# A mixing and expert layer on one core: the first tile's V gathers all ahead of the second tile's U gathers

## The chip, the cores and the metric

The kernel runs on 1 core of a Trainium2 chip. The metric is the device time of one execution in microseconds. Before the change three timed runs gave 3563.52, 3569.82 and 3569.83; the median is 3569.82. The profiled execution, from which all rows below come, took 3557.49.

## The reference, cut to what matters

One layer over 1024 tokens of width 1024, all in float32:

```
h    = layer_norm(x)
mix  = w_out . concat(window_attention(...), gated_delta_rule(...))     # "mixing"
h    = layer_norm(ALPHA * h + mix)
q    = h @ w_query                                    # 8 heads x 2 halves x 128
scores = q . sub_keys; top 16 of each half; top 16 of the 16 x 16 sums  # "top-k"
u    = expert_u[expert]        # 128 rows of 1024 per token, gathered
act  = gelu(u . h) * softmax(best)
ffn  = sum_k act[k] * expert_v[expert[k]]             # 128 more rows per token
out  = layer_norm(ALPHA * h + ffn)
```

The gated delta rule carries a state from one block of tokens to the next, so the mixing of tile t + 1 follows that of tile t. Each token picks 128 of 16384 experts, so 2 x 128 rows of 4 KB are read per token: 1.07 GB in all.

## The kernel before, in words

The tokens are worked in T = 8 tiles of 128. For each tile there are three kinds of work.

**Pieces.** Mixing and routing of a tile are cut into NPIECE = 50 numbered pieces, each with a part on TensorE, ScalarE and VectorE that hand over by semaphores: 0 to 22 are mixing up to the normalised rows h1 (5 to 9 are levels of a block inverse: two groups of small matmuls with a copy between, then a subtraction and a mask; 10 ends attention and lets the SP queue load the output weights; 11 to 14 are the state; 15, 18 and 19 multiply by w_out; 20 to 22 are the layer norm; TensorE's part of 22 transposes h1). Pieces 23 to 30 are the eight routes on TensorE (scores of all keys, lines 1122 to 1133), 31 to 36 the first top-k on VectorE, 37 to 47 the second one, 48 and 49 hand indices and gates on. Piece 49 on VectorE sends `g_tile`, for which GpSimd's queue waits in `next_slots` before it copies a tile's indices (line 974). Pieces 3, 18 and 19 have no part on VectorE.

**U gathers and dots.** GpSimd issues one indirect DMA per expert slot (`u_row`, line 944): 128 rows of 4 KB, 512 KB, into one of 8 buffers of U. VectorE makes a dot product of each (`dot`, line 2074) and sets a pair of buffers free. 128 dots are 64 halves of two.

**V gathers and weighted steps.** After all dots of a tile, gelu and gates, the V rows are gathered per token (`v_row`, line 952, into 8 buffers of V; or `v_wide`, lines 964 and 969, that takes turns of 8 buffers in V and 8 in U). TensorE adds four tokens' gathers in one weighted step (`weighted`, line 1326). Steps 0 to 31 make a tile.

Which piece stands behind which half of which engine is written out by hand in tables (lines 49 to 92), one for each engine; each engine runs its own list in order and only waits for semaphores. Halves 64 and up are the weighted steps of a stage without dots: half 64 + 2s and the next stand behind step s. The order is:

1. The front: layer norm, projections, the first tile's pieces.
2. The first tile's 128 dots, beside the second tile's pieces 0 to 30 and the folding of the query weights.
3. The "V stage": the first tile's V gathers 0 to 63 (`v_wide`), 16 weighted steps; beside them the second tile's pieces 31 to 49 and the third tile's 0 to 6 (EARLY_MIX).
4. The "U stage": 128 U gathers of the second tile and, after each two, one V gather of the first (64 to 127); 128 dots; a weighted step at every second slot; pieces 7 to 36 of the third tile in halves 1 to 31 (LATE_MIX), its pieces 37 to 49 in halves 33 to 61 (FIRST_TAIL), and the fourth tile's 0 to 22 and 31 to 36 in halves 31 to 63 (NEXT_MIX). The routes of NEXT_MIX_PE are at halves 59 to 62.
5. A loop over the next tiles: a tile's 128 U gathers and the former tile's 128 V gathers in turns of four, with the pieces of the next two tiles (TAIL, MIX). Then the last two tiles and the last tile's V gathers.

All tables are module-level names. The three lines at the centre of stage 4's second half are 81, 84 and 85:

```
NEXT_MIX = phase(list(range(23)) + list(range(31, 37)),
                 [31, 33, 34, 35, ..., 56, 57, 61, 61, 63, 63, 63, 63])
NEXT_MIX_PE = tensor_phase(NEXT_MIX, **route_phase(59, 2))
FIRST_TAIL = phase(range(37, 50), [33, 34, 38, 40, 42, 44, 46, 48, 50, 52, 54, 60, 61])
```

`phase(numbers, halves)` is a dict from piece to half; `tensor_phase` rounds the mixing pieces up to even halves and adds the routes.

Of the kernel before, what the change touches and what calls it, by code (L numbers as in the profile page):

```python
# [42 lines left out]
HEADS_UP = 31  # L43
NPIECE = 50
USEG = 32
VSEG = 16


VECTOR_AT = [0, 2, 5, 8, 11, 14, 17, 19, 21, 23, 25, 27, 30, 31, 34, 36, 38, 40, 42, 43, 46, 48, 50] + [52] * 8 + [
    64, 65, 66, 67, 68, 69, 70, 72, 73, 74, 75, 76, 77, 78, 79, 80, 81, 82, 83]  # L50
TENSOR_AT = [0, 2, 5, 8, 11, 14, 17, 19, 21, 23, 25, 27, 30, 31, 33, 36, 39, 40, 42, 43, 46, 48, 50,
             51, 52, 53, 54, 55, 56, 57, 58] + VECTOR_AT[31:49] + [88]
SCALAR_AT = [1, 2, 6, 8, 11, 14, 17, 19, 21, 23, 25, 27, 30, 31, 34, 37, 38, 40, 42, 43, 46, 48, 50] + VECTOR_AT[23:]

TENSOR_AT[35], TENSOR_AT[48], TENSOR_AT[49], SCALAR_AT[39] = 70, 88, 89, 76


def phase(numbers, halves):

    return dict(zip(numbers, halves))  # L60


def tensor_phase(vector, **more):

    at = {n: half + half % 2 for n, half in vector.items() if n < 23}
    at.update({int(n[1:]): half for n, half in more.items()})
    return at


def route_phase(first, per_half):  # L70

    return {f"n{23 + i}": first + i // per_half for i in range(8)}


EARLY_MIX = phase(range(7), [69, 71, 76, 79, 79, 84, 85])
EARLY_MIX_PE = phase(range(7), [70, 70, 82, 84, 90, 92, 94])
EARLY_MIX_ACT = phase(range(7), [70, 72, 83, 84, 90, 92, 94])
LATE_MIX = phase(list(range(7, 23)) + list(range(31, 37)),
# [92 lines left out]
def build(nc, consts, x, ln_in_g, ln_in_b, w_in, conv_w, a_sinks, b_a_log, b_dt_bias, b_norm_w, w_out,  # L171
# [5 lines left out]
    with ctx:  # L177
# [681 lines left out]
        def u_arrived(t, c):  # L859

            if isinstance(t, int) and t == 0:
                return 16 * (c // NU) + 16
            return (t * 16 + 4 + c // NU) * 16 + 16

        def v_arrived(t, c):

            if isinstance(t, int) and t == 0:
                return 32 * (4 + (c - 64) // NV) + 32
            return (t * 16 - 4 + c // NV) * 32 + 32

        def wide_arrived(t, c):

            if c % 16 < 8:
                return 32 * (108 * (t > 0) + c // 16) + 32
            return 16 * ((132 if t > 0 else 16) + c // 16) + 16

        with nc.Block() as block:
            @block.sync
# [60 lines left out]
            def _(pool):  # L939
                def u_row(e, c):  # L940
                    if c % 2 == 0:
                        pool.wait_ge(g_ufree[c // 2 % (NU // 2)], 1)
                        pool.sem_inc(g_ufree[c // 2 % (NU // 2)], -1)
                    pool.indirect_dma_start(U[:, c % NU, :], None, expert_u[0],  # L944
                                            rows(ap=eidx[:, e, c:c + 1], axis=0)).then_inc(g_u[c % NU], 16)

                def v_row(e, c):
                    if c % 4 == 0:
                        pool.wait_ge(g_vfree[c // 4 % 2], 1)
                        pool.sem_inc(g_vfree[c // 4 % 2], -1)  # L950
                    token = c % 4 * NSTEP + c // 4
                    pool.indirect_dma_start(V[:, c % NV, :], None, expert_v[0],  # L952
                                            rows(ap=eidxT[:, e, token:token + 1], axis=0)).then_inc(g_v[c % NV // 2], 16)
# [34 lines left out]
                pool.wait_ge(s_folded, 1)  # L988
                pool.sem_inc(s_folded, -1)
                nc.gpsimd.memset(Zb, 0.0).then_inc(g_zero, 1)  # L990
                for c in range(P // 2):
                    v_wide(0, c)
                next_slots(1)
                next_tokens(1)
                for q in range(P // 2):
                    u_row(1, 2 * q)
                    u_row(1, 2 * q + 1)
                    v_row(0, P // 2 + q)
                with pool.Fori(0, T // 2 - 1):
                    for e in range(2):  # L1000
                        next_slots(e)
# [11 lines left out]
            def _(pe):  # L1013
# [337 lines left out]
                def at(table, half, t):  # L1351
                    for n in pieces(table, half):
                        piece(n, t)
# [41 lines left out]
                        pe.sem_inc(g_vfree[1], 1)  # L1395
                        pe.sem_inc(s_folded, 2)
                seed()
                for s in range(VSEG):
                    weighted(0, s, True)
                    for half in (2 * (USEG + s), 2 * (USEG + s) + 1):  # L1400
                        at(TENSOR_AT, half, 1)
                        at(EARLY_MIX_PE, half, 2)
                for s in range(USEG):
                    for half in (2 * s, 2 * s + 1):
                        at(LATE_MIX_PE, half, 2)
                        at(FIRST_TAIL_PE, half, 2)
                        at(NEXT_MIX_PE, half, 3)
                    if s % 2:
                        weighted(0, NSTEP // 2 + s // 2)
                with pe.Fori(0, T - 4) as t:  # L1410
                    segment(t + 2, 2)
                segment(T - 2, 1)
# [10 lines left out]
            def _(act):  # L1423
# [113 lines left out]
                def rows_ahead():  # L1537
                    nc.scalar.copy(hx, h1n[:, :]).then_inc(b_hx, 1)
                    act.wait_ge(b_hx, 1)
                    act.sem_inc(b_h1n_free, 1)  # L1540
# [10 lines left out]
                def fill(q):  # L1551

                    act.wait_ge(g_zfree, 1)
                    act.sem_inc(g_zfree, -1)  # L1554
                    nc.scalar.copy(z_columns[:, q % 2, :, :, 0], columns[:, q, :, :]).then_inc(g_zb[q % 2], 1)  # L1555
# [36 lines left out]
                def at(table, half, t):  # L1592
                    for n in pieces(table, half):
                        piece(n, t)
# [47 lines left out]
                act.wait_ge(g_zero, 1)  # L1642
                act.sem_inc(g_zero, -1)
                weights(False)
                for s in range(VSEG):
                    if s in (4, 8, 12):
                        fill(1 + s // 4)
                    for half in (2 * (USEG + s), 2 * (USEG + s) + 1):
                        at(SCALAR_AT, half, 1)
                        at(EARLY_MIX_ACT, half, 2)  # L1650
                for s in range(USEG):
                    for half in (2 * s, 2 * s + 1):
                        at(LATE_MIX_PE, half, 2)
                        if LATE_MIX_PE[22] == half:
                            rows_ahead()
                        at(FIRST_TAIL, half, 2)
                        at(NEXT_MIX_PE, half, 3)
                    if s in (1, 9, 17):
                        fill(5 + s // 8)
                with act.Fori(0, T - 4) as t:  # L1660
                    segment(t + 2, 2)
                segment(T - 2, 1)
# [17 lines left out]
            def _(dve):  # L1680
# [445 lines left out]
                def at(table, half, t):  # L2126
                    for n in pieces(table, half):
                        piece(n, t)
# [49 lines left out]
                scale_gates()  # L2178
                seeded()
                next_rows(h1n[:, :], b_h1n_free)  # L2180
                for half in range(2 * USEG, 2 * (USEG + VSEG)):
                    at(VECTOR_AT, half, 1)
                    at(EARLY_MIX, half, 2)
                next_gates()
                for half in range(2 * USEG):
                    dot(1, 2 * half)
                    dot(1, 2 * half + 1)
                    at(LATE_MIX, half, 2)
                    at(FIRST_TAIL, half, 2)
                    at(NEXT_MIX, half, 3)  # L2190
                with dve.Fori(0, T - 4) as t:
# [34 lines left out]
```

## Time and profile before

| | us |
|---|---|
| median of the timed runs | 3569.8 |
| the profiled execution | 3557.5 |
| its span, first to last instruction | 3555.7 |
| VectorE busy | 2129.1 (60%) |
| TensorE matmul busy | 2133.0 (60%) |
| GpSimd busy (issues gathers) | 2186.9 (62%) |
| DMA, gather queue | 1073.87 MB, 78.4% of 16 engines' span |

The page shows the span in 40 equal slices, of 88.9 us each. In its lines a digit is a busy share in tenths; DMA is the share of the 16 DMA engines, and GB/s what they moved. The timeline of an engine lists instructions by start, duration, engine, line and operands; in brackets stands how long the engine was idle before one, and what ended that. A releaser with a q (DVEq, PEq, POOLq) is the engine's own queue: it stood at a semaphore wait in that line.

### The profile page before, as it was taken

How to read it: one execution, taken by the hardware profiler on the slowest of the kernel's cores; microseconds unless marked ns; L12 is line 12 of the kernel's file. 1: busy time of each engine (PE TensorE's matmuls, PEld its weight loads, DVE VectorE, ACT ScalarE, POOL GpSimd, SP SyncE). 2: the span in 40 equal slices, each digit the busy share in tenths (PEclk: the TensorE clock that was granted, in tenths of full speed). 3: DMA queues.
4: the chain of work that ended last, by engine and by line, in shares of the span. 5: the costliest groups of instructions: out<-in, count | busy, mean ns of one | idle time of the engine just before them, and what ended most of it. 6: DMA issues, size and time to landing. Idle time of an engine off the chain costs nothing. (4 is left out here: it accounts for less than half of the span.)

```text
span 3555.7 us, 32715 instructions
## 1 busy us (share of the span) xinstructions
PE 2133.0 (60%) x9905; PEld 1065.0 (30%) x9905; DVE 2129.1 (60%) x4910; ACT 380.0 (11%) x697; POOL 2186.9 (62%) x2079
## 2 busy tenths in 40 slices
PE   6899967576756746564656466646574333333354
PEld 4665746324324323221412142214221000100011
DVE  3343277776676787567856785678567654544400
ACT  2231123111010010001100110011000000000000
POOL 1000025775653667777777777777777777777775
PEclk9999989777676777775877677857785555566578
DMA  8514247997975989999999999999999999999998
GB/s 274 164 57 119 61 147 256 362 346 294 370 279 198 340 318 373 406 406 395 371 407 405 389 366 408 403 391 376 406 409 403 386 383 400 387 409 409 392 402 338
DMA packets 400092, 1191.67 MB, mean 335 GB/s; under 512 B 54737, under 2 KB 122658, under 8 KB 397986
## 3 DMA queue, kind: packets, MB, share of 16 engines
q0 software_dynamic: 294912, 1073.87, 78.4%
q1 hardware_dynamic: 39970, 75.68, 5.9%
q10 hardware_dynamic: 65024, 39.89, 3.9%
q8 instruction: 86, 1.41, 0.2%
q14 instruction: 100, 0.82, 0.1%
HBM read 1168.29 MB, written 21.00 MB: 334 GB/s over the span
## 5 line engine op out<-in xcount | busy, mean ns | idle before, releaser
L2074 DVE CUSTOM_DVE_ANT_0 U<-U,h1c 128x1024 f32<-128x1024 f32 x940 | 1133.6, 1226 | 656.0 <-DMA U<-in_expert_u,eidx 602.8
L944 POOL DMA_INDIRECT U<-in_expert_u,eidx x1024 | 1100.4, 1075 | 490.3 <-issue 278.7
L1326 PE MATMUL bank<-V,ZH 128*32 128x512 f32 x3712 | 728.0, 926 | 1012.0 <-DMA V<-in_expert_v,eidxT 989.9
L952 POOL DMA_INDIRECT V<-in_expert_v,eidxT x832 | 881.4, 1059 | 286.2 <-issue 225.5
L1326 PEld LDWEIGHTS bank<-V,ZH 128*32 128x32 f32 x3712 | 145.6, 146 | 1486.8 <-issue 1486.7
L301 PE MATMUL bank<-V,U 128*128 128x387 f32 (+2 forms) x1056 | 316.3, 459 | 11.2 <-PEq L299 11.1
L974 POOL COPY eidx<-eidx_n 128x128 uint32<-128x128 uint32 x8 | 3.2, 402 | 443.0 <-POOLq L973 443.0
L301 PEld LDWEIGHTS bank<-V,U 128*128 128x128 f32 x1056 | 201.5, 193 | 116.3 <-issue 19.7
L1131 PE MATMUL bank<-wq,arena 128*128 128x512 f32 x400 | 188.7, 620 | 8.9 <-PEq L1254 8.9
L1084 PE MATMUL bank<-arena 128*128 128x512 f32 x224 | 118.9, 676 | 27.5 <-PEq L1090 14.0
L363 DVE SCALAR_TENSOR_TENSOR U<-bank,U 128x384 f32<-128x384 f32 (+3 forms) x108 | 61.8, 572 | 117.6 <-DVEq L358 107.0
L2074 DVE CUSTOM_DVE_ANT_0 U<-U,ZH 128x1024 f32<-128x1024 f32 x84 | 100.4, 1224 | 38.1 <-DMA U<-in_expert_u,eidx 32.5
L1555 ACT COPY ZH<-actT 128x16 f32<-128x16 f32 x64 | 13.3, 221 | 1016.5 <-ACTq L1554 1016.5
L1770 DVE BATCH_NORM_STATS2 stb<-pre 128x6 f32<-128x512 f32 x32 | 20.6, 684 | 167.5 <-DVEq L2084 166.3
L964 POOL DMA_INDIRECT V<-in_expert_v,eidxT x96 | 93.2, 971 | 38.8 <-issue 23.9
L969 POOL DMA_INDIRECT U<-in_expert_v,eidxT x96 | 93.2, 971 | 35.5 <-issue 25.4
L1131 PEld LDWEIGHTS bank<-wq,arena 128*128 128x128 f32 x400 | 76.8, 198 | 113.2 <-issue 113.2
L1326 PE MATMUL bank<-U,ZH 128*32 128x512 f32 x384 | 60.2, 756 | 47.0 <-DMA U<-in_expert_v,eidxT 47.0
L2074 DVE DVE_READ_ACCUMULATOR2_ANT dots<- 128x1 f32 x1024 | 84.3, 82 | 0.0
L1032 PE MATMUL bank<-raw 128*128 128x128 f32 x256 | 60.0, 322 | 35.4 <-PEq L1029 35.4
L1101 PEld LDWEIGHTS bank<-lnr,C 32*128 32x128 f32 x512 | 74.8, 230 | 20.0 <-issue 20.0
L1101 PE MATMUL bank<-lnr,C 32*128 32x128 f32 x512 | 79.0, 322 | 0.8 <-PEq L1349 0.8
(298 smaller groups left out, 2590.5 us busy)
## 6 DMA issues: line engine op xcount, KB each, us to landing
arena<-in_w_out SPq DMA_DIRECT2D x56, 512.0 KB, 6.9
U<-in_w_in ACTq DMA_DIRECT2D x36, 512.0 KB, 3.9
U<-in_expert_u,eidx POOLq DMA_INDIRECT x1024, 6.8
V<-in_expert_v,eidxT POOLq DMA_INDIRECT x928, 6.8
raw<-proj_dram SPq DMA_DIRECT2D x8, 1344.0 KB, 24.6
wq<-in_w_query SPq DMA_DIRECT2D x4, 2048.0 KB, 15.6
proj_dram<-U ACTq DMA_DIRECT2D x42, 192.0 KB, 1.9
arena<-w_dram SPq DMA_DIRECT2D x6, 1024.0 KB, 8.0
```

Source lines behind the costliest of these rows:

```text
L301: last = nc.tensor.matmul(unit_ps[v % 2][:, 0:past + n], wbuf[:, load % 4, k, :], hT[:, k, lo - past:lo + n], start=k == 0, stop=k == KD - 1)
L363: nc.vector.scalar_tensor_tensor(y, ps, cw[:, i:i + 1], y, ALU.mult, ALU.add).then_inc(s_dve, 1)
L944: pool.indirect_dma_start(U[:, c % NU, :], None, expert_u[0], rows(ap=eidx[:, e, c:c + 1], axis=0)).then_inc(g_u[c % NU], 16)
L952: pool.indirect_dma_start(V[:, c % NV, :], None, expert_v[0], rows(ap=eidxT[:, e, token:token + 1], axis=0)).then_inc(g_v[c % NV // 2], 16)
L964: pool.indirect_dma_start(V[:, c % 16, :], None, expert_v[0], index).then_inc(g_v[c % 16 // 2], 16)
L969: pool.indirect_dma_start(U[:, c % 16 - 8, :], None, expert_v[0], index).then_inc(g_u[c % 16 - 8], 16)
L1032: nc.tensor.matmul(g[1][:, h * P:(h + 1) * P], XT[:, h, :], Pm[:, h, :], start=True, stop=True)
L1084: return nc.tensor.matmul(b0[:, 512 * n:512 * n + 512], yT[:, k, :], w[:, 512 * n:512 * n + 512], start=k == 0, stop=k == KD - 2)
L1101: last = nc.tensor.matmul(banks[1 + i][:, c * P:(c + 1) * P], ident[0:4 * KD, j:j + 1].to_broadcast([4 * KD, P]), lnr[:, :], start=True, s ...
L1131: last = nc.tensor.matmul(o, h1T[:, k, :], w[:, 512 * group:512 * group + 512], start=k == 0, stop=k == KD - 1)
L1326: last = nc.tensor.matmul(acc_ps[NSTEP * j:NSTEP * j + NSTEP, 512 * n:512 * n + 512], Zb[:, at - i:at - i + NSTEP], buf[j][:, 512 * n:512 ...
L2074: ins = nc.vector.tensor_tensor_reduce(out=U[:, c % NU, :], in0=U[:, c % NU, :], in1=rows, scale=1.0, scalar=0.0, op0=ALU.mult, op1=ALU.ad ...
```

## The change

The constant VSEG is gone. GpSimd gathers all 128 V rows of the first tile in wide form ahead of the second tile's index copies, and then the 128 U rows of the second tile alone. TensorE's weighted steps 0 to 31 of the first tile all stand in the V stage, with the pieces of TENSOR_AT (second tile) and FIRST_MIX_PE (third tile, 0 to 30) behind them; ScalarE and VectorE follow with FIRST_MIX_ACT and FIRST_MIX. The U stage has no weighted steps, and calls FIRST_TOP where it called LATE_MIX. `fill` of the columns and `rows_ahead` move with them, and the thresholds of the semaphores are counted anew. The tables NEXT_MIX, NEXT_MIX_PE, FIRST_TAIL and FIRST_TAIL_PE get new lines above the ones shown before, which the diff doesn't touch.

```diff
--- before.py
+++ after.py
@@ -43,16 +43,15 @@
 HEADS_UP = 31
 NPIECE = 50
 USEG = 32
-VSEG = 16
 
 
 VECTOR_AT = [0, 2, 5, 8, 11, 14, 17, 19, 21, 23, 25, 27, 30, 31, 34, 36, 38, 40, 42, 43, 46, 48, 50] + [52] * 8 + [
-    64, 65, 66, 67, 68, 69, 70, 72, 73, 74, 75, 76, 77, 78, 79, 80, 81, 82, 83]
+    64, 65, 66, 67, 68, 69, 71, 73, 74, 76, 77, 79, 81, 83, 85, 87, 89, 90, 91]
 TENSOR_AT = [0, 2, 5, 8, 11, 14, 17, 19, 21, 23, 25, 27, 30, 31, 33, 36, 39, 40, 42, 43, 46, 48, 50,
-             51, 52, 53, 54, 55, 56, 57, 58] + VECTOR_AT[31:49] + [88]
+             51, 52, 53, 54, 55, 56, 57, 58] + VECTOR_AT[31:]
 SCALAR_AT = [1, 2, 6, 8, 11, 14, 17, 19, 21, 23, 25, 27, 30, 31, 34, 37, 38, 40, 42, 43, 46, 48, 50] + VECTOR_AT[23:]
 
-TENSOR_AT[35], TENSOR_AT[48], TENSOR_AT[49], SCALAR_AT[39] = 70, 88, 89, 76
+TENSOR_AT[35], TENSOR_AT[48], TENSOR_AT[49], SCALAR_AT[39] = 70, 98, 100, 79
 
 
 def phase(numbers, halves):
@@ -72,7 +71,22 @@
     return {f"n{23 + i}": first + i // per_half for i in range(8)}
 
 
-EARLY_MIX = phase(range(7), [69, 71, 76, 79, 79, 84, 85])
+FIRST_MIX = phase([0, 1, 2, 4, 5, 6, 7, 8, 9, 10, 11, 12, 13, 14, 15, 16, 17, 20, 21, 22],
+                  [70, 72, 75, 78, 80, 82, 84, 86, 88, 92, 93, 94, 95, 96, 97, 98, 99, 100, 101, 102])
+FIRST_MIX_PE = phase([0, 2, 3, 4, 5, 6, 7, 8, 9, 10, 11, 12, 13, 15, 16, 18, 19, 20, 22] + list(range(23, 31)),
+                     [70, 80, 82, 86, 88, 90, 92, 94, 96, 100, 102, 104, 106, 108, 110, 112, 114, 114, 120,
+                      121, 121, 122, 122, 123, 123, 124, 124])
+FIRST_MIX_ACT = phase([0, 1, 2, 5, 6, 7, 8, 9, 10, 14, 15, 20, 21, 22],
+                      [70, 75, 80, 88, 90, 92, 94, 96, 100, 107, 109, 116, 118, 120])
+FIRST_TOP = phase(range(31, 37), range(6))
+FIRST_TOP_PE = {35: 6}
+FIRST_TAIL = phase(range(37, 50), [7, 9, 12, 14, 18, 20, 24, 26, 30, 32, 35, 50, 52])
+FIRST_TAIL_PE = {48: 49, 49: 54}
+NEXT_MIX = phase(list(range(23)) + list(range(31, 37)),
+                 [6, 8, 10, 11, 13, 15, 17, 19, 21, 23, 25, 27, 29, 31, 33, 34, 36, 38, 39, 39, 42, 44, 46,
+                  50, 51, 53, 55, 57, 59])
+NEXT_MIX_PE = tensor_phase(NEXT_MIX, **route_phase(48, 2))
+MIX = phase(range(7), [69, 71, 76, 79, 79, 84, 85])
 EARLY_MIX_PE = phase(range(7), [70, 70, 82, 84, 90, 92, 94])
 EARLY_MIX_ACT = phase(range(7), [70, 72, 83, 84, 90, 92, 94])
 LATE_MIX = phase(list(range(7, 23)) + list(range(31, 37)),
@@ -860,19 +874,17 @@
 
             if isinstance(t, int) and t == 0:
                 return 16 * (c // NU) + 16
-            return (t * 16 + 4 + c // NU) * 16 + 16
+            return (t * 16 + 8 + c // NU) * 16 + 16
 
         def v_arrived(t, c):
 
-            if isinstance(t, int) and t == 0:
-                return 32 * (4 + (c - 64) // NV) + 32
-            return (t * 16 - 4 + c // NV) * 32 + 32
+            return (t * 16 - 8 + c // NV) * 32 + 32
 
         def wide_arrived(t, c):
 
             if c % 16 < 8:
-                return 32 * (108 * (t > 0) + c // 16) + 32
-            return 16 * ((132 if t > 0 else 16) + c // 16) + 16
+                return 32 * (104 * (t > 0) + c // 16) + 32
+            return 16 * ((136 if t > 0 else 16) + c // 16) + 16
 
         with nc.Block() as block:
             @block.sync
@@ -988,14 +1000,12 @@
                 pool.wait_ge(s_folded, 1)
                 pool.sem_inc(s_folded, -1)
                 nc.gpsimd.memset(Zb, 0.0).then_inc(g_zero, 1)
-                for c in range(P // 2):
+                for c in range(P):
                     v_wide(0, c)
                 next_slots(1)
                 next_tokens(1)
-                for q in range(P // 2):
-                    u_row(1, 2 * q)
-                    u_row(1, 2 * q + 1)
-                    v_row(0, P // 2 + q)
+                for c in range(SLOTS):
+                    u_row(1, c)
                 with pool.Fori(0, T // 2 - 1):
                     for e in range(2):
                         next_slots(e)
@@ -1395,18 +1405,15 @@
                         pe.sem_inc(g_vfree[1], 1)
                         pe.sem_inc(s_folded, 2)
                 seed()
-                for s in range(VSEG):
+                for s in range(NSTEP):
                     weighted(0, s, True)
                     for half in (2 * (USEG + s), 2 * (USEG + s) + 1):
                         at(TENSOR_AT, half, 1)
-                        at(EARLY_MIX_PE, half, 2)
-                for s in range(USEG):
-                    for half in (2 * s, 2 * s + 1):
-                        at(LATE_MIX_PE, half, 2)
-                        at(FIRST_TAIL_PE, half, 2)
-                        at(NEXT_MIX_PE, half, 3)
-                    if s % 2:
-                        weighted(0, NSTEP // 2 + s // 2)
+                        at(FIRST_MIX_PE, half, 2)
+                for half in range(2 * USEG):
+                    at(FIRST_TOP_PE, half, 2)
+                    at(FIRST_TAIL_PE, half, 2)
+                    at(NEXT_MIX_PE, half, 3)
                 with pe.Fori(0, T - 4) as t:
                     segment(t + 2, 2)
                 segment(T - 2, 1)
@@ -1642,21 +1649,16 @@
                 act.wait_ge(g_zero, 1)
                 act.sem_inc(g_zero, -1)
                 weights(False)
-                for s in range(VSEG):
-                    if s in (4, 8, 12):
+                for s in range(NSTEP):
+                    if 4 <= s <= 24 and s % 4 == 0:
                         fill(1 + s // 4)
                     for half in (2 * (USEG + s), 2 * (USEG + s) + 1):
                         at(SCALAR_AT, half, 1)
-                        at(EARLY_MIX_ACT, half, 2)
-                for s in range(USEG):
-                    for half in (2 * s, 2 * s + 1):
-                        at(LATE_MIX_PE, half, 2)
-                        if LATE_MIX_PE[22] == half:
-                            rows_ahead()
-                        at(FIRST_TAIL, half, 2)
-                        at(NEXT_MIX_PE, half, 3)
-                    if s in (1, 9, 17):
-                        fill(5 + s // 8)
+                        at(FIRST_MIX_ACT, half, 2)
+                rows_ahead()
+                for half in range(2 * USEG):
+                    at(FIRST_TAIL, half, 2)
+                    at(NEXT_MIX_PE, half, 3)
                 with act.Fori(0, T - 4) as t:
                     segment(t + 2, 2)
                 segment(T - 2, 1)
@@ -2178,14 +2180,14 @@
                 scale_gates()
                 seeded()
                 next_rows(h1n[:, :], b_h1n_free)
-                for half in range(2 * USEG, 2 * (USEG + VSEG)):
+                for half in range(2 * USEG, 2 * (USEG + NSTEP)):
                     at(VECTOR_AT, half, 1)
-                    at(EARLY_MIX, half, 2)
+                    at(FIRST_MIX, half, 2)
                 next_gates()
                 for half in range(2 * USEG):
                     dot(1, 2 * half)
                     dot(1, 2 * half + 1)
-                    at(LATE_MIX, half, 2)
+                    at(FIRST_TOP, half, 2)
                     at(FIRST_TAIL, half, 2)
                     at(NEXT_MIX, half, 3)
                 with dve.Fori(0, T - 4) as t:
```

## Rows read from the trace of the kernel before

**Rows 1.** The page, the span in 40 slices: GB/s that the DMA engines moved.
```profile
GB/s 274 164 57 119 61 147 256 362 346 294 370 279 198 340 318 373 406 406 395 371 407 405 389 366 408 403 391 376 406 409 403 386 383 400 387 409 409 392 402 338
```

**Rows 2.** Timeline of DVE: half 31 of the U stage, and the loop's first dot.
```profile
1023.26 1.22 DVE L2074 CUSTOM_DVE_ANT_0 U<-U,h1c 128x1024 f32<-128x1024 f32 x1
...
1024.40 0.69 DVE L1809 TENSOR_TENSOR arena<-C,gates 128x512 f32<-128x512 f32 x1
...
1261.97 1.23 DVE L2074 CUSTOM_DVE_ANT_0 U<-U,ZH 128x1024 f32<-128x1024 f32 x1 [0.41 <-DVEq L2134]
```

**Rows 3.** Timeline of POOL: the index copy of the second tile and its first U gather.
```profile
838.38 0.29 POOL L974 COPY eidx<-eidx_n 128x128 uint32<-128x128 uint32 x1 [4.92 <-POOLq L973]
...
848.03 0.96 POOL L944 DMA_INDIRECT U<-in_expert_u,eidx  x1 [8.91 <-POOLq L943]
```

**Rows 4.** Windows: busy us of each engine, granted clock, DMA share, GB/s.
```profile
750.00:775.00 25.00, 13.53 (x75) 4.63 (x68) 22.36 (x135) 0.00 (x0) 18.91 (x21) 0.77 1.03 410
738.00:848.00 110.00, 69.24 (x358) 30.05 (x358) 76.75 (x292) 13.77 (x29) 66.48 (x66) 0.72 0.83 315
848.00:1024.00 176.00, 119.81 (x495) 66.69 (x497) 119.11 (x300) 13.44 (x26) 117.86 (x105) 0.75 0.94 352
1024.00:1260.00 236.00, 146.56 (x606) 85.19 (x598) 169.23 (x454) 25.54 (x48) 109.65 (x104) 0.71 0.74 262
```

**Rows 5.** Waits of DVE, 1024 to 1260: us in total, times, longest.
```profile
DVE raw L1745 <- DVEq L1744: 14.0, 4, 5.1
DVE arena L1723 <- DVEq L1722: 9.4, 2, 9.2
...
DVE U L2074 <- DMA U<-in_expert_u,eidx: 1.4, 4, 0.6
```

**Rows 6.** Timeline of DVE in the V stage and the first half of the U stage.
```profile
750.93 1.68 DVE L1971 MAX8 wq<-bank 128x8 f32<-128x128 f32 x8 [0.49 <-DVEq L1968]
...
772.44 0.69 DVE L1809 TENSOR_TENSOR arena<-C,gates 128x512 f32<-128x512 f32 x1 [0.60 <-DVEq L1987]
...
793.03 0.99 DVE L2035 TENSOR_TENSOR wq<-C,wq 128x800 f32<-128x800 f32 x1 [0.24 <-DVEq L2030]
...
829.27 0.99 DVE L2035 TENSOR_TENSOR wq<-C,wq 128x800 f32<-128x800 f32 x1 [0.24 <-DVEq L1731]
...
854.63 1.23 DVE L2074 CUSTOM_DVE_ANT_0 U<-U,h1c 128x1024 f32<-128x1024 f32 x1 [0.19 <-DVEq L2096]
...
860.70 0.68 DVE L1745 TENSOR_TENSOR raw<-raw,bank 128x512 f32<-128x512 f32 x1
...
886.59 0.69 DVE L1745 TENSOR_TENSOR raw<-raw,bank 128x512 f32<-128x512 f32 x1 [0.89 <-DVEq L1744]
...
888.38 0.42 DVE L1723 TENSOR_TENSOR arena<-bank,att 128x256 f32<-128x256 f32 x1 [0.26 <-DVEq L1722]
...
950.80 1.22 DVE L1940 SCALAR_TENSOR_TENSOR pre<-pre,bank 128x1024 f32<-128x1024 f32 x1 [10.33 <-DVEq L1939]
...
963.44 1.22 DVE L1954 TENSOR_TENSOR h1n<-pre,bank 128x1024 f32<-128x1024 f32 x1
```

**Rows 7.** Timeline of PE: pieces 2 and 3 of the third tile, and what follows.
```profile
808.72 1.94 PE L1156 MATMUL bank<-C,arena 128*128 128x128 f32 x8 [5.82 <-PEq L1154]
...
823.29 3.37 PE L1326 MATMUL bank<-U,ZH 128*32 128x512 f32 x16
```

**Rows 8.** Timeline of PE: levels, weighted steps and the transposes of h1.
```profile
883.34 1.13 PE L1022 MATMUL bank<-raw,arena 128*128 128x128 f32 x8 [0.71 <-PEq L1020]
...
932.95 3.64 PE L1326 MATMUL bank<-V,ZH 128*32 128x512 f32 x16 [9.18 <-DMA V<-in_expert_v,eidxT]
...
964.96 1.94 PE L1249 MATMUL bank<-C,h1n 128*128 128x128 f32 x8 [3.73 <-PEq L1247]
...
1000.27 1.92 PE L1326 MATMUL bank<-V,ZH 128*32 128x512 f32 x16
...
1058.22 1.92 PE L1326 MATMUL bank<-V,ZH 128*32 128x512 f32 x16
...
1093.38 2.05 PE L1022 MATMUL bank<-raw,arena 128*128 128x128 f32 x8 [2.66 <-PEq L1020]
```

## The prediction

> **What bounds the kernel now.** I read the page's 40 slices first: from the seventeenth on some 400 GB/s move and stay, before it there are holes, the deepest, 198, in the thirteenth [rows 1]. The part behind is the loop over tiles at the DMA's rate, and nothing in it changes. So the question is when the loop starts: the vector engine's first dot of the third tile stands at 1261.97 [rows 2]. What delays that start by x delays the end by x.
>
> Two stages stand ahead. In the V stage (from 738) the first tile's first 64 V gathers run, and the vector engine has no dots: it does pieces 31 to 49 of the second tile and 0 to 6 of the third. In the U stage (from 848.03, the first U gather [rows 3]) 128 U gathers and 64 V gathers run beside 128 dots, the third tile's other pieces and the fourth's mixing. The windows show two halves: until 1024 DMA has a share of 0.94; from 1024 to 1260 it is 0.74 at 262 GB/s, and the vector engine is busy 169 of 236 us [rows 4]. There the chain of the mixing pieces binds and not the DMA: the vector engine waits for TensorE and ScalarE, and only 1.4 us for gathered data [rows 5].
>
> **What the change really does.** Of two assignments the later one stands. The diff puts new NEXT_MIX, NEXT_MIX_PE, FIRST_TAIL and FIRST_TAIL_PE above lines 81 to 86, and those lines stay below. So the third tile's tail remains at halves 33 to 61, and the fourth's mixing at halves 31 to 63. New are FIRST_MIX (the third tile's pieces 0 to 30, in the V stage), FIRST_TOP (its 31 to 36, at halves 0 to 5) and the order of gathers. Halves 6 to 30 of the U stage then hold nothing but 50 dots, and the half that its chain binds keeps all its pieces.
>
> **The V stage, new.** Up to piece 0 of the third tile at 772.44 [rows 6] all is as before.
> - Piece 0 to the end of piece 10, before 772.4 to 888.8 [rows 6], 116 us. TensorE's piece 2 came at 808.72 [rows 7], behind a vector engine that had three pieces more ahead of it, of three operations of 0.99 us each [rows 6]. Now piece 2 takes their place at 793.03 [rows 6]; with its own 5.2 us TensorE gets it at 798.2. From there to the end of piece 3 on TensorE was 808.72 to 823.29 [rows 7], 14.6 us, so now 813. Piece 4 lasted from there to 829.27 [rows 6]: 5.7 us, so 819. Then six rounds (pieces 5 to 10): masks, two groups of matmuls with a copy between, subtraction. Before, four of them stood at 860.70 to 886.59 [rows 6], 8.6 us apart with 2 to 4 dots in each. I take 8, without dots but with a weighted step of 1.92 [rows 8] in TensorE's queue: 867. The second tile's tail fills waits and adds nothing. Bounds for these 95 us: 80 (vector work alone is some 70) to 112 (hardly better than before).
> - Piece 10 to piece 20, before 888.8 to 950.80 [rows 6]: 62 us. SP's queue loads the output weights two at a time here, and TensorE stood 9.18 us in a weighted step for a V gather [rows 8]. TensorE has seven weighted steps here now and not four, but mostly while it waits for loads. Between 53 and 65 us; 58, so 925.
> - Pieces 20 to 22, before 950.80 to 964.66 with 7 dots of 1.15 in it [rows 2, 6]: 5.9 without them, and some 3 of ScalarE's steps that the dots hid: 934. Meanwhile TensorE has the norm rows (7 us) and steps 26 to 28, and comes to piece 22 at 941.
> - Transposes and eight routes, before 964.96 to 1000.27 with one weighted step [rows 8]: 35.3 us, and two steps more, 3.8. Step 30 ends at 973, step 31 at 981.
>
> 128 V gathers of 0.524 MB at the 410 GB/s of an all-V stretch [rows 4] are 1.28 us each, 164 in all, from 738 to 902: the gathers wait for TensorE, not TensorE for them. A U gather of the second tile needs a U buffer that steps 30 and 31 free, so POOL's queue, with everything behind it, stands from about 945 to 973. That is the new wait. The second tile's index copy, once bound by piece 49, is late for nobody: piece 49 comes near 864.
>
> Rows 4 show 410 GB/s in the all-V stretch. The Trainium skill, "DMA: Bandwidth & Descriptors", section "Where 436 GB/s comes from", says that for such transfers some 358 GB/s of HBM bind; by it a gather takes 1.46 us, and the 42 gathers below 8 us more. The trace disagrees.
>
> **The U stage, new.** First data at 980: 973 and the 6.6 us from 848.03 to the first dot at 854.63 [rows 3, 6]. Pieces 31 to 36 take 20.9 us (750.93 to 771.8 [rows 6]) and 12 dots 13.8: half 6 begins at 1015. Then 50 dots: 8 from full buffers at 1.15, 42 at 1.28, 63 us: half 31 at 1078. Before, its piece 0 of the fourth tile stood at 1024.40 [rows 2]: 54 us later. Halves 31 to 63 took 236.4 us (1024.4 to 1260.8). With no weighted steps in TensorE's queue two go from the path, 1.92 each: that ahead of piece 3, at 1058.22 [rows 8], for which the vector engine waited 9.2 us [rows 5], and one among the last routes. The V gathers gone bring nothing, as no dot waits for data. Bounds: 25 us less (the waits of rows 5 halved) to 15 more (rival 3). I take 4 less: the waits are round trips and not contention.
>
> **Sum.** 54 - 4 = 50 us later at the loop's start and at the end. Against the profiled execution: 3557.5 + 50 = 3607.5 (its span of 3555.7 and 1.8 around it). The timed runs before have their median 12.3 above it, at 3569.8; so I predict 3569.8 + 50 = 3620.
>
> **Rivals.**
> 1. *Faster: the V stage runs at the gathers' rate.* Its last gather is issued at 902, step 30 ends at about 905, first U data are there at 912, half 31 comes 98 us later at 1010, 14 before 1024.4; with the 4, 18 us faster: 3552. For it: the vector engine has some 100 us of work in 230 there, and TensorE was busy 69 of 110 us in the old stage [rows 4]. Against: piece 20 came 62 us after piece 10, and the routes alone take 29. The turning point is step 31 ending at 981 - 50 = 931; the floors (80, 53, 9, 40 after 772) put it at 954.
> 2. *A smaller loss: halves 31 to 63 shrink by 25* as TensorE answers at once: 3599. For: 14.0 us of wait at the level pieces [rows 5]. Against: most of these have no weighted step ahead of them.
> 3. *A larger loss: a cold TensorE.* The first 8 records of a level took 1.13 us at 883.34 and 2.05 at 1093.38 [rows 8], and the granted clock is 0.71 from 1024 on with weighted steps in between [rows 4]. Without them ten chain trips can lose 1.5 us each, and 19 us stand above my sum: 3639. The Trainium skill, "TensorE: Matmul & The Clock Gate", section "HAM oscillation", says that waits between short bursts send the array back to the half clock each time; by it this rival is the likely one.
> 4. *The change does what its name says*, the fourth's mixing from half 6 on. The stage then goes by the vector engine: 147 us of dots, 93 of the other work in 1024 to 1260, 21 of tops, and some 48 of wait after 980: 1289, 28 later: 3598. Against stands the order of the assignments.
>
> **How the numbers follow.** Forecast 0.70; rival 1 0.04; 2 0.10; 3 0.12; 4 0.01; and 0.03 for a V stage that ends near 931, at no difference. A measurement can tell 0.2%, 7 us, from none. The range takes in a V stage 20 us shorter to 10 longer and the second half's bounds in part: 25 to 75 us later, 3595 to 3645. Slower 0.93, same 0.03, faster 0.04.
>
> **What would show it.** Right: the V stage's last weighted step between 970 and 990; POOL idle for 20 us or more ahead of the second tile's first U gather, at about 973; 50 dots in a row from about 1015, spaced by data, with DMA full; piece 0 of the fourth tile near 1078, and still some 230 us from there to the third tile's first dot. Wrong: that piece soon after piece 36 (then the tables count otherwise), a V stage that ends before 940, or a second half under 215 us.

## The result, and the profile after

| us | before | changed |
|---|---|---|
| median of 4 timed runs | 3569.1 | 3610.2 (3601.5 to 3617.1) |
| ratio, 95% interval | | 1.0117 [1.0089, 1.0146] |
| the profiled execution; its span | 3557.5; 3555.7 | 3604.9; 3603.1 |
| the loop's first dot | 1261.97 | 1301.12 |

The kernel is 41 us slower (32 to 52); 3620 in 3595 to 3645 was forecast. Every experiment below was timed beside fresh runs of the kernel before, and its ratio is to those: their medians were 3563.3 for e1 to e4, 3565.3 for e5, 3561.4 for e8 and e9. Here is the timeline of VectorE in the changed kernel (columns as in [rows 2]; the dot is now line 2076, piece 0 line 1811):
```profile
773.58 0.69 DVE L1811 TENSOR_TENSOR arena<-C,gates 128x512 f32<-128x512 f32 x1 [0.60 <-DVEq L1989]
...
959.84 1.23 DVE L2076 CUSTOM_DVE_ANT_0 U<-U,h1c 128x1024 f32<-128x1024 f32 x1 [36.53 <-DMA U<-in_expert_u,eidx]
...
995.59 1.23 DVE L2076 CUSTOM_DVE_ANT_0 U<-U,h1c 128x1024 f32<-128x1024 f32 x1 [0.28 <-DVEq L1989]
...
1068.07 1.22 DVE L2076 CUSTOM_DVE_ANT_0 U<-U,h1c 128x1024 f32<-128x1024 f32 x1 [0.84 <-DMA U<-in_expert_u,eidx]
...
1069.22 0.69 DVE L1811 TENSOR_TENSOR arena<-C,gates 128x512 f32<-128x512 f32 x1
...
1301.12 1.23 DVE L2076 CUSTOM_DVE_ANT_0 U<-U,ZH 128x1024 f32<-128x1024 f32 x1 [0.41 <-DVEq L2136]
```
The V stage ends at the dot of 959.84, which stood at 854.63 [rows 6]: VectorE has stood 36.5 us for the first U data. Then come twelve dots with the six top pieces, then 50 dots alone (995.59 to 1069.2), and only after them piece 0 of the fourth tile, 44.8 later than in [rows 2]. The tables did what the order of the assignments says. The stretch from there to the loop's first dot is 231.9 long and was 237.6, so 39.1 us of loss are left at the loop's start.

TensorE from piece 19 to the end of the V stage (columns as in [rows 7, 8]; weighted steps are line 1336, norm rows 1111, transposes of h1 1259, routes 1141), and GpSimd's queue there (index copy line 986, U gather 956), which answers to [rows 3]:
```profile
913.65 3.83 PE L1111 MATMUL bank<-lnr,C 32*128 32x128 f32 x32
917.42 5.29 PE L1336 MATMUL bank<-U,ZH 128*32 128x512 f32 x32
925.38 1.92 PE L1336 MATMUL bank<-V,ZH 128*32 128x512 f32 x16 [2.67 <-DMA V<-in_expert_v,eidxT]
927.24 1.09 PE L1259 MATMUL bank<-C,h1n 128*128 128x128 f32 x8
...
952.42 1.92 PE L1336 MATMUL bank<-U,ZH 128*32 128x512 f32 x16
954.28 6.28 PE L1141 MATMUL bank<-wq,arena 128*128 128x512 f32 x14
...
961.34 1.93 PE L1336 MATMUL bank<-U,ZH 128*32 128x512 f32 x16
```
```profile
931.45 0.30 POOL L986 COPY eidx<-eidx_n 128x128 uint32<-128x128 uint32 x1
931.91 0.29 POOL L991 COPY eidxT<-eidxT_n 128x128 uint32<-128x128 uint32 x1 [0.16 <-POOLq L988]
955.16 0.96 POOL L956 DMA_INDIRECT U<-in_expert_u,eidx  x1 [22.95 <-POOLq L955]
```
Step 30 (952.42), which sets the first U buffers free, stands behind six of the eight routes, and GpSimd waits 22.95 us for it. Step 31 (961.34) is the last of the stage. The stages as windows, which answer to [rows 4] (after the length: busy us of TensorE's matmuls, its weight loads, VectorE, ScalarE and GpSimd; then granted clock, DMA share, GB/s):
```profile
750.00:775.00 25.00, 11.56 (x72) 3.38 (x71) 22.00 (x132) 0.00 (x0) 19.21 (x20) 0.77 1.02 409
739.00:849.00 110.00, 75.02 (x462) 40.24 (x462) 78.81 (x297) 18.61 (x42) 75.22 (x77) 0.80 0.97 369
849.00:963.00 114.00, 99.59 (x529) 43.80 (x521) 24.64 (x45) 8.82 (x14) 54.10 (x58) 0.97 0.85 323
963.00:1069.00 106.00, 5.92 (x33) 5.27 (x29) 94.13 (x251) 2.65 (x4) 72.29 (x65) 0.54 0.86 308
1069.00:1300.00 231.00, 126.44 (x437) 81.95 (x437) 169.12 (x455) 22.59 (x43) 79.51 (x77) 0.66 0.62 209
```
The second row has DMA at 0.97, from 0.83 [rows 4]; the third pays for it: TensorE busy 99.6 of 114 us while VectorE, which carries the stages behind, works 24.6. The last row has 169.12 us of VectorE's work, where it was 169.23. Its waits, which answer to [rows 5]:
```profile
DVE raw L1747 <- DVEq L1746: 13.0, 4, 5.1
DVE arena L1725 <- DVEq L1724: 8.3, 2, 8.1
```

### The profile page after: what moved, and what is told of

Read it like the earlier page. It is cut to its first block and busy times, and to the rows that moved or that the text cites. A ratio compares the mean times of both kernels' runs of the same rounds, so it can differ in the third digit from the quotient of the medians.

```text
span 3603.1 us, 32731 instructions
## 1 busy us (share of the span) xinstructions
PE 2117.7 (59%) x9905; PEld 1056.2 (29%) x9905; DVE 2130.8 (59%) x4910; ACT 380.0 (11%) x697; POOL 2184.5 (61%) x2079
## 5 line engine op out<-in xcount | busy, mean ns | idle before, releaser
L2076 DVE CUSTOM_DVE_ANT_0 U<-U,h1c 128x1024 f32<-128x1024 f32 x940 | 1134.1, 1226 | 681.8 <-DMA U<-in_expert_u,eidx 630.0
L1336 PE MATMUL bank<-V,ZH 128*32 128x512 f32 x3584 | 700.2, 922 | 989.7 <-DMA V<-in_expert_v,eidxT 989.7
L964 POOL DMA_INDIRECT V<-in_expert_v,eidxT x768 | 816.8, 1064 | 257.1 <-issue 211.0
L315 PEld LDWEIGHTS bank<-V,U 128*128 128x128 f32 x1056 | 201.1, 193 | 118.1 <-issue 21.6
L976 POOL DMA_INDIRECT V<-in_expert_v,eidxT x128 | 121.5, 949 | 60.5 <-issue 33.1
L981 POOL DMA_INDIRECT U<-in_expert_v,eidxT x128 | 123.2, 963 | 52.2 <-issue 34.3
L1336 PE MATMUL bank<-U,ZH 128*32 128x512 f32 x512 | 78.4, 745 | 44.9 <-DMA U<-in_expert_v,eidxT 44.9
L1094 PEld LDWEIGHTS bank<-arena 128*128 128x128 f32 x224 | 47.7, 226 | 105.3 <-issue 103.9
```

The source lines that it names most:

```text
L315: last = nc.tensor.matmul(unit_ps[v % 2][:, 0:past + n], wbuf[:, load % 4, k, :], hT[:, k, lo - past:lo + n], start=k == 0, stop=k == KD - 1)
L976: pool.indirect_dma_start(V[:, c % 16, :], None, expert_v[0], index).then_inc(g_v[c % 16 // 2], 16)
L981: pool.indirect_dma_start(U[:, c % 16 - 8, :], None, expert_v[0], index).then_inc(g_u[c % 16 - 8], 16)
L1094: return nc.tensor.matmul(b0[:, 512 * n:512 * n + 512], yT[:, k, :], w[:, 512 * n:512 * n + 512], start=k == 0, stop=k == KD - 2)
L1336: last = nc.tensor.matmul(acc_ps[NSTEP * j:NSTEP * j + NSTEP, 512 * n:512 * n + 512], Zb[:, at - i:at - i + NSTEP], buf[j][:, 512 * n:512 ...
L2076: ins = nc.vector.tensor_tensor_reduce(out=U[:, c % NU, :], in0=U[:, c % NU, :], in1=rows, scale=1.0, scalar=0.0, op0=ALU.mult, op1=ALU.ad ...
```

## The experiments

**The two parts apart, and the tables.** *e2_gathers_only* is the kernel before with the new order of gathers and steps alone. LATE_MIX and EARLY_MIX stay:
```
-  for c in range(P // 2): v_wide(0, c)        +  for c in range(P): v_wide(0, c)
-  for q in range(P // 2): u_row(1, 2*q); u_row(1, 2*q+1); v_row(0, P//2 + q)
+  for c in range(SLOTS): u_row(1, c)
-  for s in range(VSEG): weighted(0, s, True)  +  for s in range(NSTEP): weighted(0, s, True)
 (left out here: the U stage's own weighted steps go; fill and the thresholds follow)
```


> The kernel before with only the order of the gathers changed: all 128 V gathers and 32 weighted steps in the V stage; every mixing piece stays where it was (third tile's pieces 7 to 30 in halves 1 to 31 of the U stage). Theory: steps 16 to 31 run at the gathers' rate and end at about 930; then the U stage takes its old 406 us less 5 to 10, because its chain and not its V gathers bound it: first dot of the third tile at about 1335, time about 3640. Rival (the moved mixing pieces are what hurt, by standing in TensorE's way): this kernel keeps them out of the V stage and lies near the kernel before, 3570 to 3590.

Measured: 3632.8, ratio 1.0199 [1.0178, 1.0220]; the loop's first dot at 1319.3. The theory's 3640 was near, the rival's 3570 to 3590 is out. So the order of gathers costs about 70 us, and the move of the third tile's mixing gives 29 of them back: the change is the sum of a bad edit and a good one. The U stage's first dot came at 930.3, 76 later than [rows 6] have it, though no route delayed the steps: from 870 on each waited 1.5 to 6.1 us for gathered rows. From there to the loop's first dot were 389 us in place of 407, where 5 to 10 less had been expected.

*e1_tables* takes out the old block, so that the new tables count:
```
-NEXT_MIX = phase(... [31, 33, 34, ..., 63, 63])      -NEXT_MIX_PE = ... route_phase(59, 2)
-FIRST_TAIL = phase(... [33, 34, 38, ..., 60, 61])    -FIRST_TAIL_PE = {48: 60, 49: 62}
```


> The changed kernel with the later assignments of NEXT_MIX, NEXT_MIX_PE, FIRST_TAIL and FIRST_TAIL_PE taken out, so that the new tables stand. Theory (the loop's start is what counts, and in the changed kernel it is late because halves 6 to 30 hold only dots while halves 31 to 63 hold the whole chain): the V stage ends as there, at about 963; half 6 begins at 995; then 116 dots (133 us), the tail (40), the fourth tile's mixing (40) and tops (21) and some 25 of wait: first dot of the third tile at about 1254 instead of 1301, time about 3561 to 3570. Rival (the loss lies in the order of the gathers, tables or not): nothing moves, first dot near 1300, time 3610.

Measured: 3583.6, ratio 1.0050 [1.0033, 1.0067]. The rival is out, and the theory was too hopeful by 20 us at the first dot and by 14 in time. The fourth tile's piece 0 came at 1003.3, the loop's first dot at 1274.1, 27 ahead of the changed kernel. VectorE was busy 229 of 273 us from 1000 to 1273, more than any other engine. The shadowed tables cost the change 24 us by the two ratios; without that it would still be slower than before.

*e3_tail_spread* moves only the third tile's pieces 37 to 47 into halves 7 to 35:
```
-FIRST_TAIL = phase(range(37, 50), [33, 34, 38, 40, 42, 44, 46, 48, 50, 52, 54, 60, 61])
+FIRST_TAIL = phase(range(37, 50), [7, 9, 12, 14, 18, 20, 24, 26, 30, 32, 35, 60, 61])
```


> The changed kernel with the third tile's tail pieces 37 to 47 at the new halves (7 to 35) and 48 and 49 where they are. Theory: the stretch of 50 dots, bound by data at 74 us, grows to some 90 (50 dots of 1.15 and 32 of tail), and the second half falls by about 24 (38 of tail work leaves it, 14 of that had filled waits): first dot of the third tile at about 1292 instead of 1301, time about 3601. Rival (the second half is bound by TensorE's and ScalarE's round trips alone): second half stays at 231, the time rises by 16 to about 3626. Rival (vector work alone binds): second half falls by 38, time about 3588.

Measured: 3593.1, ratio 1.0084 [1.0057, 1.0111]; piece 0 of the fourth tile at 1087.0, 18 later, the loop's first dot at 1288.1, 13 earlier. That lies between the theory (1292, 3601) and the rival by which vector work alone binds (a second half shorter by 38; it was 31, 201.1 for 231.9). The pieces, some 38 us of work, had a price of 18 where they were put, as the dots there wait for data anyway, and gave 31 where they were taken away: about 7 of them had filled waits of the fourth tile's chain.

**The head of the U stage.** *e4_routes_moved* lets the steps pass the routes:
```
-FIRST_MIX_PE = phase([...] + list(range(23, 31)), [..., 121, 121, 122, 122, 123, 123, 124, 124])
+FIRST_TOP = phase(range(31, 37), [4, 5, 8, 9, 10, 11])
+FIRST_TOP_PE = {**phase(range(23, 31), [0, 0, 1, 1, 2, 2, 3, 3]), 35: 12}
```


> The changed kernel with the third tile's eight routes taken from the end of the V stage to halves 0 to 3 of the U stage on TensorE, and pieces 31 to 36 at halves 4, 5, 8, 9, 10, 11. Theory (the routes, 29 us, hold back weighted steps 29 to 31 and so the first U gathers): the last weighted step ends at about 935 instead of 963, the first dot of the U stage is at about 938 instead of 960, half 31 at about 1038, first dot of the third tile about 1269, time about 3578. Rival (the V stage is bound by the gathers' rate there): last weighted step still after 955 and time near 3605.

Measured: 3588.8, ratio 1.0074 [1.0052, 1.0096]; first dot of the stage at 943.6 (16 earlier), piece 0 at 1054.8 (14 earlier), the loop's first dot at 1287.4 (14 earlier). The theory had 22 at the first mark and 32 at the last. It was right that the routes held the steps back, and wrong in the size: without them the last two steps stood 4.19 and 2.16 us for gathered rows, so that the rival, the gathers' rate, binds next. The routes' place was worth 16 us at the head of the stage and 14 at its end.

**Both, and what opens the loop.** *e5_both* is e1 and e4 together, the fourth tile's mixing from half 11:
```
 (e1_tables with e4_routes_moved's FIRST_TOP and FIRST_TOP_PE)
+FIRST_TAIL = phase(range(37, 50), [12, 14, 15, 17, 19, 21, 24, 26, 30, 32, 35, 50, 52])
+NEXT_MIX: pieces 0 to 22 at [11, 13, 15, ..., 43, 45, 47], 31 to 36 at [51, 52, 54, 56, 58, 59]; routes from 49
```


> The changed kernel with both edits of before: the new tables take effect (as e1_tables) and pieces 23 to 30 of the third tile go from the end of the V stage to halves 0 to 3 (as e4_routes_moved). The fourth tile's mixing starts at half 11. Theory A (VectorE bounds the U stage, both gains add): first dot of the U stage at 943.6, as in e4_routes_moved; the stage lasts the 308 us of e1_tables (964.9 to 1272.9), so scale_gates at 1252, and the timed median 20 below e1_tables: 3563, which is the time of the kernel before. Rival B (the gains overlap, because the dots at the head of the stage have to wait for gathers, 37.5 us of such waits in e4_routes_moved, and the mixing starts five halves later): scale_gates at 1265 to 1272, median 3575 to 3584. Rival C (the index copy for the fourth tile's slots still comes only 12 us before the loop's first dot, and so the loop pays again): scale_gates at 1252 but median 3570.

Measured: 3576.2, ratio 1.0025 [1.0013, 1.0037]. The loop's first dot came at 1258.0, which is 4 *ahead* of the kernel before, and still the kernel was 11 us slower. Theory A's own mark for the stage was missed by 5, its time by 13; rival C fits (its 1252 by 5, its 3570 by 6). That refutes a premise of the prediction too: the first dot alone isn't the loop's clock. GpSimd's index copies tell more. In each block the first row is the third tile's, the second the fourth's; the blocks are of the kernel before, of e5_both and of e8_late_tops:
```profile
1225.95 0.29 POOL L974 COPY eidx<-eidx_n 128x128 uint32<-128x128 uint32 x1 [3.04 <-POOLq L973]
...
1603.10 0.30 POOL L974 COPY eidx<-eidx_n 128x128 uint32<-128x128 uint32 x1
```
```profile
1244.10 0.30 POOL L979 COPY eidx<-eidx_n 128x128 uint32<-128x128 uint32 x1
...
1610.11 0.30 POOL L979 COPY eidx<-eidx_n 128x128 uint32<-128x128 uint32 x1
```
```profile
1228.83 0.57 POOL L979 COPY eidx<-eidx_n 128x128 uint32<-128x128 uint32 x1
...
1599.92 0.30 POOL L979 COPY eidx<-eidx_n 128x128 uint32<-128x128 uint32 x1
```
The loop's gathers start at this copy. In e5_both it stands behind the last U gather, whose buffer a dot of half 59 sets free; in the kernel before it waited 3.04 us more, for piece 49. In the kernel before, 36 us of VectorE's work (four pieces in half 63 among it) lie between the copy and the loop's first dot, and gathers run beside them; in e5_both only 13.9. *e8_late_tops* puts that work back and nothing else:
```
-  NEXT_MIX: ..., 31 to 36 at [51, 52, 54, 56, 58, 59]
+  NEXT_MIX: ..., 31 to 36 at [61, 61, 63, 63, 63, 63]
```


> e5_both with pieces 31 to 36 of the fourth tile's mixing at halves 61 to 63 again (in e5_both: 51 to 59), nothing else. In e5_both GpSimd's copy of the third tile's indices, which opens the gathers of the loop, came at 1244.1, 12.7 ahead of scale_gates at 1256.8; in the kernel before it came at 1226.0, 36 ahead of the loop's first dot; and e5_both is 11 us slower than before though its scale_gates are not later. Theory A (the loop's clock starts at this copy, which follows the dots of half 59, so that pieces behind half 60 cost the gathers nothing): the copy at 1220 to 1226, scale_gates at 1250 to 1260, the fourth tile's copy at 1592 to 1603 (1610.1 in e5_both, 1603.1 before), the timed median 3556 to 3568. Rival B (the last dot and scale_gates alone set the loop's start): the copy is 20 earlier, but the fourth tile's copy stays at 1608 to 1612 and the median at 3576.

Measured: 3561.1, ratio 0.9993 [0.9977, 1.0009] to the kernel before. The first dot of its loop stands at 1257.96, where e5_both has it at 1258.03; the copy is 15.3 earlier, the fourth tile's 10.2 earlier, and the time 11 lower, each ratio taken to its own runs of the kernel before (15 by the plain medians, which were not taken side by side). Theory A holds, but for a copy that it wanted at 1226 or earlier and that came at 1228.83; rival B is out. It is no version that beats the kernel before: it is equal to it.

*e9_first_tops* is e8 with the third tile's tops later. It was built on a wait of 8.3 us that was taken to be at half 4 of e5_both:
```
-FIRST_TOP = phase(range(31, 37), [4, 5, 8, 9, 10, 11])
+FIRST_TOP = phase(range(31, 37), [8, 9, 10, 11, 12, 13])      (the pieces behind: up to 2 halves later)
```


> e8_late_tops with pieces 31 to 36 of the third tile at halves 8 to 13 in place of 4, 5, 8 to 11, and the pieces behind them shifted by up to two halves. In e5_both VectorE waited 8.3 us at half 4 for the scores (L1958). Theory A (this wait is worth its length): scale_gates and the copy 5 to 8 us earlier than in e8_late_tops, the median 5 to 8 lower. Rival B (the dots put in its place wait for gathers, 1.44 us apart against 1.15 for a dot): within 2 us of e8_late_tops.

Measured: 3566.2, ratio 1.0010 [0.9999, 1.0021], the copy at 1236.7. Theory A fell, and rival B's number as well: it was not equal but 5 worse, against e8 across overlapping intervals. The premise was a misreading. These are e5_both's first top operation of the third tile, at half 4, and of the fourth, at half 51:
```profile
959.46 1.69 DVE L1966 MAX8 wq<-bank 128x8 f32<-128x128 f32 x8 [2.56 <-DVEq L1958]
...
1205.30 1.69 DVE L1966 MAX8 wq<-bank 128x8 f32<-128x128 f32 x8 [8.26 <-DVEq L1958]
```
The 8.3 us are the fourth tile's, and e8 had already taken them away by moving its tops; at half 4 there were 2.56 to win, and none in e8's own trace. In its place e9's dots, put together at the head, waited longer for gathered rows: 7.0 us behind the first dot up to 998, for 3.8 in e8. That is part of the 5 us; the rest is open. e8's edit, then, did two things: it moved the tops and it ended this wait. Its dots waited 7.4 us for gathers instead, and its first dot stands where it stood.

**All marks side by side.** How much later than in the kernel before, in us, from each kernel's one profiled execution; the last column is the timed median against that of the runs beside it:

| | loop's first dot | third tile's copy | fourth tile's copy | last copy | median |
|---|---|---|---|---|---|
| changed | 39.1 | 39.2 | 39.5 | 45.5 | 41 |
| e2_gathers_only | 57.3 | 57.3 | 58.4 | 63.8 | 70 |
| e3_tail_spread | 26.1 | 26.1 | 26.4 | 33.5 | 30 |
| e4_routes_moved | 25.5 | 25.4 | 24.9 | 33.5 | 25 |
| e1_tables | 12.1 | 34.5 | 22.4 | 34.4 | 20 |
| e5_both | -3.9 | 18.1 | 7.0 | 9.4 | 11 |
| e8_late_tops | -4.0 | 2.9 | -3.2 | 3.4 | 0 |
| e9_first_tops | 1.1 | 10.7 | 3.5 | 10.1 | 5 |

Where dot and copy moved together, the time moved about as far (e2 lost 13 more). Where they parted (e1, e5, e8, e9), the dot alone promises too little time and the copy alone too much; the fourth tile's copy lies between them, and the median within 4 us of it. So the copy counts beside the dot, and is not the clock by itself. (e1's profiled execution was the slowest of its seven, 13.5 above their median.)

**What slows the 50 dots.** In the changed kernel they took 73.6 us where 63 were forecast. *e6_short_dots* keeps the gathers and shrinks these dots, *e7_half_rows* keeps the dots and halves the gathers' bytes:
```
 e6:  dot(1, 2 * half, wide=16 if 6 <= half < 31 else D)
 e7:  u_row(1, c, D // 2 if 12 <= c < 70 else D)
```


> Leaves out part of the dot products: the dots of halves 6 to 30 of the U stage (50 of the second tile's) take 16 of the 1024 columns, so VectorE is idle while GpSimd issues the same gathers. In the changed kernel these gathers were issued 1.44 us apart (45 in 65 us; mean 1.14 each and 0.30 between), at 347 GB/s, and a dot took 1.31. Theory A (full dots beside it slow GpSimd's issue): the issues fall to 0.94 each, 1.25 apart as in the V stage, 400 GB/s or more; half 6 to half 31 takes 62 us instead of 73.6. Rival B (the transfers themselves go no faster, the issue is held back by them): 1.44 apart, 347 GB/s, 72 us all the same.

> Computes part of the second tile's dots on other data: gathers 12 to 69 of the U stage move half rows (2 KB of each 4 KB row), the dots keep their length. Theory A (full dots beside it slow GpSimd's issue): issues still 1.4 apart with means near 1.14, at half the GB/s; half 6 to half 31 stays at 70 to 74 us. Rival B (the issue is held back by the transfers): issues 0.94 each and 1.25 apart, until they wait for the dots' buffers; 50 dots at 1.31 make 66 us.

So e6 leaves 1008 of 1024 columns out of these dots, and e7 half of each of 58 gathers; each was run once. GpSimd's U gathers from 1000 on, as one group (issue ns min/median/max, then first and last start in us), of the changed kernel, of e6 and of e7:
```profile
L956 POOL DMA_INDIRECT U<-in_expert_u,eidx x48: 937/979/1988, 1000.2 to 1068.3; - x48
```
```profile
L956 POOL DMA_INDIRECT U<-in_expert_u,eidx x42: 937/941/946, 1000.7 to 1054.4; - x42
```
```profile
L956 POOL DMA_INDIRECT U<-in_expert_u,eidx x34: 945/1212/1987, 1000.1 to 1054.1; - x34
```
The mean issue was 1.16 us in the changed kernel, 1.45 from start to start. Without full dots no issue took over 946 ns, a gather that didn't wait for a buffer came 1.24 behind the last, and half 6 to half 31 took 64.2 us (1004.5 to 1068.7), with the dots, which wait for data, 1.28 apart, the forecast's own pace:
```profile
1031.67 0.18 DVE L2076 CUSTOM_DVE_ANT_0 U<-U,h1c 128x16 f32<-128x16 f32 x1 [1.10 <-DMA U<-in_expert_u,eidx]
1032.95 0.22 DVE L2076 CUSTOM_DVE_ANT_0 U<-U,h1c 128x16 f32<-128x16 f32 x1 [1.10 <-DMA U<-in_expert_u,eidx]
```
With half the bytes, at 161 GB/s, the issues were no shorter but *longer*, 1.64 apart, and the stretch took 78.8. So the dots slow the issue, and the transfers don't; rival B is refuted by both. Theory A's numbers fit in e6 (64.2 for 62) and not in e7, where it had 1.4 apart and 70 to 74 us; why half the bytes make the issue longer is open. The dots' price is 9 to 10 us (73.6 for 64.2). In e6 it brought the loop's first dot no further than 1301, as the e6 stage began 9 us late (its half 6 at 1004.5, not 995.6), so this is read from the stretch and not from the time, 3603.3 (e7: 3609.5).

## Why the prediction was right, point by point

- *Tables shadowed.* Right: piece 0 of the fourth tile at 1069.2 and the second half as it was. e1 shows it is worth 24 us of time, and 27 at the first dot. Rival 4 was priced right in kind; e1's first dot is at 1274, the rival said 1289.
- *V stage to the end of piece 4.* Piece 2 on TensorE at 799.8 (798.2 forecast), piece 4 at 813 to 819 as said, piece 10's end at 864.4 (867).
- *Pieces 10 to 20.* Mis-sized: 58 us forecast with 53 as the least, 50 measured (864.4 to 914.0).
- *Pieces 20 to 22 and the routes.* Mis-sized: the forecast had TensorE at piece 22 at 941; it was there at 927.2, and step 30 ended at 954.3, not 973. Of the 19 us difference 11 were there at piece 20 and 3 more by piece 22's transposes; the rest is in the routes (granted clock 1.00 from 927 to 963, and 0.88 from 964 to 1002 in the kernel before). The last step ended at 963.3, which misses the prediction's own mark of 970 to 990; it stays above its 940.
- *The new wait.* Right in kind: GpSimd stood 22.95 us ahead of the first U gather (28 forecast), and the data came 5.5 us after the step that freed the buffer.
- *The 50 dots.* Mis-sized the other way: 1.28 each for 42 of them took an all-V stretch as its row [rows 4], where no dot runs beside the issue. Measured 73.6 for 63; e6 and e7 show the cause. The rate at which the DMA can move these rows is not the cause: without full dots the same gathers landed 1.28 apart. A stage head 19 us early and dots 10.6 us too slow cancel by half, which is luck: the fourth tile's piece 0 at 1069 for 1078.
- *Halves 31 to 63.* 230.8 to scale_gates at 1300.0, 232.4 forecast, 236.4 before. Rival 2 is out (waits 13.0 and 8.3 for 14.0 and 9.4). Rival 3 is out: the granted clock did fall to 0.66 from 0.71, yet the stretch got shorter. The 8 matmul records that open a round of the chain took either some 2.05 us or 1.13, as in these two:
```profile
1137.12 2.05 PE L1032 MATMUL bank<-raw,arena 128*128 128x128 f32 x8 [2.67 <-PEq L1030]
1146.43 1.13 PE L1032 MATMUL bank<-raw,arena 128*128 128x128 f32 x8 [0.96 <-PEq L1030]
```
Of six such groups four took the long time, and five of six in the kernel before: the rounds had been mostly slow already, with the weighted steps in them, which leaves little to lose. By "HAM oscillation" of the Trainium skill's "TensorE: Matmul & The Clock Gate" it was the likely rival; the low clock was there, the extra price was not.
- *Sum.* 50 forecast at the loop's start, 39.1 measured there and 47.4 between the two profiled executions, 41 between medians (45 to 49 against the later medians of the kernel before). The last index copy is 45.5 late (3029.4, 3074.9), so 6 us were lost in the loop, which the prediction had at nothing. From the fourth tile's copy to the last every other kernel loses too, 2 (e5) to 12 us (e1). What these are is not settled. They bring the sum nearer to its 50, which is luck again.
- *"What delays that start by x delays the end by x", the start being the first dot.* True here only because the change left the last halves alone: copy and dot moved by 39.2 and 39.1. e5_both and e8_late_tops, with the same first dot and 11 us apart, show that the copy counts as well.

## What to carry to other kernels

When a gather queue feeds a loop, read its start from the queue's own first instruction (here the index copy) too, and not from the first consumer alone. Work of the consumer that stands behind the release on which that instruction waits delays the queue less than the same work ahead of it: moving 6 pieces there left the first dot at 1258.0 and saved 11 us. Putting all of one kind of transfer ahead fills the DMA for that stage but takes the other engine's work out from under it: here DMA went from 0.83 to 0.97 in a stage, and VectorE stood idle 90 of 114 us in the next. Take the pace of a gather from a stretch with the same neighbours, and look whether a name that an edit sets is set again below.

## What the runs showed of the hardware

GpSimd's issue of an indirect gather takes 0.94 us where VectorE has next to no work (e6) and up to 1.99 beside VectorE's dots, which have two inputs in SBUF and are 1.15 apart. The first issues beside eight back-to-back dots of the changed kernel:
```profile
1000.23 1.99 POOL L956 DMA_INDIRECT U<-in_expert_u,eidx  x1 [0.30 <-issue]
1002.52 1.99 POOL L956 DMA_INDIRECT U<-in_expert_u,eidx  x1 [0.30 <-issue]
1004.81 1.99 POOL L956 DMA_INDIRECT U<-in_expert_u,eidx  x1 [0.30 <-issue]
```
Each is 1.05 longer than the 0.94 of its like, near the 1.15 of one dot, and they start 2.29 apart, which is two dots. The Trainium skill, "SBUF — State Buffer", section "Who interferes with whom", says that a VectorE instruction with two SBUF inputs contends with a GpSimd instruction that reads SBUF, and that one such instruction, tensor_tensor, was not seen to stall a DMA. By the first sentence the gather, whose indices are read from SBUF, waits for a dot to end, and the trace agrees. The second is of another instruction than the dot, and does not carry over to it: these gathers were issued 1.45 apart beside full dots and 1.24 without (e6). What the issue waits for, the read of its indices or something else of the dot, was not tried by itself: a dot with one input elsewhere would tell.
